# Order of the first block's pool scans on VectorE, and an early silu on ScalarE, in a two-layer encoder kernel

### What does this kernel compute?

```
shift, scale, gate = split(silu(c) @ ada_w + ada_b)
h = rmsnorm(x, pre_g) * (1 + scale) + shift
a, g_a, u, v_b, g_b, q, k, v_c, g_c, z_lr, g_m = split(h @ w_in)
y_a = pool_scale * ((trailing_mean(a, window 2/4/8/16 per group) - a) @ pool_w) * silu(g_a)
y_b = spatial gating of u, v_b * silu(g_b)
y_c = rmsnorm(gated linear attention of q, k, v_c) * silu(g_c)
m   = sum_i sigmoid(gm_i) * (y_i @ w_o_i)
x   = x + gate * rmsnorm(m @ w_out, post_g)
```

### What does the change do?

In layer 0 VectorE now takes the scan and difference of items 0 to 3 (all of block 0) by the end of its second step, ahead of the result of item 0 and of the normalisation of the first late tile. The order of everything else, and layer 1, stay. ScalarE runs a silu on one column at the end of the squares and inverse roots of block 0, and the square of tile 8, which writes the same scratch tile, waits for it.

```diff
@@ act_x0_sq
+            if t == 8:
+                act.wait_ge(*at("P0.silu", 0))
@@ act_head
+            act.wait_ge(*at("P0.sq", 0, 7))
+            act.activation(out=junk0[:, 0:1], in_=epsc, func=AF.Silu).then_inc(*ev("act_P0", "P0.silu", 0))
             act_x0_mod(act, 0, (0, 1))
             act_x0_mod(act, 0, (4, 5))
@@ ahead of dve_A
+        def a_steps(l):
+            for step in range(22):
+                if step >= 2:
+                    yield 2, step - 2
+                if step < 20:
+                    yield "x", step
+                    for i in {1: (1, 2, 3), 2: (), 3: ()}.get(step, (step,)) if l == 0 else (step,):
+                        yield 0, i
@@ dve_A
-            for _, s, it in steps(20, (2, 0)):
-                if s is None:
-                    continue
+            for s, it in a_steps(l):
                 bi, g = AITEMS[it]
                 c0, Wd, tl = BLOCKS[bi]
-                if s == 0:
+                if s == "x":
                     if l == 0:
                         dve_late(dve, it)
                     elif it < 5:
                         dve_Ostep(dve, 0, NTILE + it)
+                elif s == 0:
                     ab, w = (abuf if bi < 4 else abS)[g], POOL_W[g]
```

### What does the profiler show before the change?

One profiled execution on the slowest core, in us unless ns is written; L12 is line 12 of the kernel. 1 busy time (PEld: TensorE's weight loads), 2 busy tenths in 40 slices (PEclk: granted clock), 3 DMA queues, 4 the chain that ended last, 5 costly groups with the idle time before them and its releaser, 6 DMA issues.

```text
span 1607.3 us, 28019 instructions; the slowest of 8 cores (1602.8 to 1607.3 us)
## 1 busy us (share of the span) xinstructions
PE 1480.2 (92%) x8722; PEld 728.6 (45%) x8722; DVE 867.0 (54%) x1597; ACT 636.7 (40%) x1487; POOL 358.3 (22%) x432
## 2 busy tenths in 40 slices
PE   1688999998999999999778999999989999999997
PEld 1244454555444444544333444445544444444443
DVE  1266666767434443444778747667763343434365
ACT  3363415666332222222655362366653222222244
POOL 2020013665110101010443001245531010100036
PEclk9799999999999999999999999999999999999999
DMA  9937405233844647153954032422285013403056
GB/s 186 200 57 103 56 1 76 41 49 65 128 51 69 80 66 92 27 80 65 242 199 86 1 53 37 60 37 48 50 133 71 2 24 43 58 9 53 1 205 228
DMA packets 160720, 125.93 MB, mean 78 GB/s; under 512 B 63508, under 2 KB 149092, under 8 KB 160576
## 3 DMA queue, kind: packets, MB, share of 16 engines
q0 software_dynamic: 85584, 61.71, 29.5%
q1 hardware_dynamic: 74992, 62.43, 14.0%
HBM read 152.92 MB, written 19.78 MB: 107 GB/s over the span
## 4 chain that ended last, share of the span: by engine, by line
PE 77%; DVE 9%; ACT 5%; issue 5%; DMA 3%; POOL 1%; DVEq 0%; ACTq 0%; POOLq 0%; SPq 0%
PE bank L352 71%; DMA arena<-ada_w 3%; DVE arena L1426 1%; PE bank L652 1%; DVE arena L1438 1%; DVE arena L1323 1%; PE bank L654 1%; PE bank L660 1%; DVE arena L1410 1%; DVE arena L1446 1%; ACT arena L916 1%; DVE arena L1459 1%; DMA arena<-arena 1%; DVE arena L1176 1%; ACT arena L913 1%
## 5 line engine op out<-in xcount | busy, mean ns | idle before, releaser
L352 PE MATMUL bank<-arena 128*128 128x512 bf16 (+3 forms) x7552 | 1378.3, 341 | 13.9 <-DMA arena<-ada_w 5.6
L352 PEld LDWEIGHTS bank<-arena 128*128 128x128 bf16 (+1 forms) x7552 | 632.0, 98 | 705.3 <-issue 33.1
L1392 DVE TENSOR_TENSOR arena<-bank,arena 128x512 f32<-128x512 f32 (+1 forms) x240 | 142.8, 598 | 319.5 <-PE bank L352 304.3
L970 ACT ACTIVATE arena<-bank 128x512 f32<-128x512 f32 (+1 forms) x240 | 125.3, 523 | 445.5 <-DVE arena L1399 218.1
L1656 POOL TENSOR_TENSOR arena<-arena 128x1024 f32<-128x1024 f32 (+1 forms) x34 | 85.4, 2512 | 156.8 <-DVE arena L1410 88.0
L1572 POOL TENSOR_SCALAR arena<-arena 128x256 bf16<-128x256 f32 x120 | 108.7, 922 | 38.5 <-DVE arena L1354 38.4
L1295 DVE TENSOR_TENSOR arena<-arena,bank 128x512 bf16<-128x512 bf16 (+1 forms) x80 | 46.0, 592 | 65.9 <-ACT bank L881 65.9
L1499 POOL DMA_DIRECT2D arena<-w_oa x8 | 6.1, 764 | 325.4 <-PE bank L352 317.6
L881 ACT ACTIVATE bank<-bank 128x512 f32<-128x512 f32 (+1 forms) x80 | 39.5, 509 | 72.3 <-PE bank L352 72.2
L1438 DVE SCALAR_TENSOR_TENSOR arena<-bank,arena 128x512 f32<-128x512 f32 (+1 forms) x68 | 47.9, 745 | 34.4 <-ACT arena L1017 34.4
L1514 POOL DMA_DIRECT2D arena<-w_in x22 | 19.7, 899 | 177.6 <-PE bank L352 135.0
(11 more groups left out here) (147 smaller groups left out, 1134.2 us busy)
## 6 DMA issues: line engine op xcount, KB each, us to landing
arena<-w_in POOLq DMA_DIRECT2D x22, 1024.0 KB, 15.7
arena<-xin SPq DMA_DIRECT2D x32, 512.0 KB, 10.9
arena<-ada_w POOLq DMA_DIRECT2D x12, 1024.0 KB, 22.6
arena<-w_in POOLq DMA_DIRECT2D x24, 512.0 KB, 15.7
x1s<-arena SPq DMA_DIRECT2D x16, 512.0 KB, 4.8
arena<-x1s SPq DMA_DIRECT2D x16, 512.0 KB, 6.1
y<-arena SPq DMA_DIRECT2D x16, 512.0 KB, 3.8
arena<-w_oc POOLq DMA_DIRECT2D x8, 512.0 KB, 9.2
```

The source lines that it names most:

```text
L352: ins = pe.matmul(out, lhsT=lhs(k), rhs=rhs(k), start=(k == 0), stop=(k == n - 1))
L970: act.activation(out=gsg[i][:, 0:Wd], in_=banks[bank("M.g", l, dm, bi, i)][:, 0:Wd], func=AF.Sigmoid).then_inc(*ev("act_M", "M.sig", l, dm ...
L1392: dve.tensor_tensor(out=t_, in0=p, in1=gsg[i][:, 0:Wd], op=ALU.mult).then_inc(*ev("dve_M", "M.mul", l, dm, bi, i))
```

### How fast was the old version?

| | |
|---|---|
| median of three runs | 1609.61 us |
| lowest run | 1608.41 us |
| profiled execution | 1608.82 us |
| span of its slowest core (core 1) | 1607.3 us |
| spans of the eight cores | 1602.8 to 1607.3 us |
| TensorE busy | 1480.2 us (92%) |
| VectorE busy | 867.0 us (54%) |
| ScalarE busy | 636.7 us (40%) |
| GpSimd busy | 358.3 us (22%) |
| TensorE busy, 66.3 to 78 us | 7.86 of 11.7 us, granted clock 0.98 |
| TensorE busy, 78 to 93 us | 12.17 of 15 us, granted clock 0.84 |
| TensorE busy, 93 to 123 us | 27.30 of 30 us, granted clock 0.97 |
| TensorE busy, 147 to 800 us | 633.53 of 653 us, granted clock 0.99 |

### What did the forecast say?

In layer 0's pool stage no engine was taken as full; TensorE's waits set the time. Stops of 6.57 us less 2.1 left, plus 1.4 us of clock, gave 5.9 us: 1603.8 us, range 1601.0 to 1607.0.

### Faster or slower?

The edit hardly moved the run time (-0.27%).

The changed kernel takes 1605.56 us (median of 15 runs) against 1609.13 us. The ratio of the two is 0.9973, interval 0.9965 to 0.9981: about 4.3 us or 0.27% faster, inside the predicted range, at some three quarters of the predicted gain of 5.9 us. The ratio leaves out the runs in which one die was held at a lower clock (five after, one before) and the medians do not, so it gives 4.3 us where they differ by 3.6.

The account below looks back on a forecast made before the run.

Parts of the forecast that it names:

- VectorE's order: Layer 0's pool stage: third and fourth scans, moved ahead, fill VectorE's idle time; block 2's last transposes come 6.2 us earlier.
- The table load: ScalarE at 68.27 us: loses a 1.28 us load, so block 1's last modulation ends near 75.9 us instead of 77.2.
- The clock term: TensorE behind its first stop: sixteen matmuls take 5.05 us against 3.6 us soon after; 1.4 us counted as won.
- The sum: Counted on TensorE in layer 0's pool stage: 6.57 us of stops less 2.1 left, plus 1.4 us of clock, is 5.9.
- Passing the lead on: Behind 93 us TensorE is nearly full and passes the lead on to the end; later weight loads have slack.
- a late transfer: Case against: a later transfer absorbs the head start while early scans and ScalarE's wait cost time; kernel about 1611 us.

### Why was the prediction right in its direction and its path, and too large in its sum?

It said 1603.8 us, in a range of 1601.0 to 1607.0, and 5.9 us faster. Measured were 1605.56 us and 4.3 us faster (ratio 0.9973, interval 0.9965 to 0.9981); a second set of runs gave 0.9979 (0.9969 to 0.9988).

**The main cause.** In layer 0's pool stage VectorE's third and fourth scans stood, in its fixed order, behind the normalisation of late tiles, which waited for ScalarE and GpSimd, although their inputs lay ready. TensorE stood still for 3.84, 1.22 and 1.51 us behind that. With the four scans of the first block taken at once, one stop of 2.18 us is left, and the kernel is 4.3 us faster. With that order alone, and ScalarE's table load where it was, the kernel is at a ratio of 0.9986; with the early silu alone it is at 0.9998, no measurable difference (intervals 0.9975 to 0.9997 and 0.9988 to 1.0008). At the transposes of the pool history, late in the stage, the order alone is 4.1 us ahead in the mean of the cores, the silu alone 0.5, both together 5.4. The silu pays only once the order has made ScalarE the one that TensorE waits for: then its 1.28 us reach TensorE in full. In the time of the whole kernel the order alone and the whole change can't be told apart for certain, as the intervals of 0.9986 and 0.9973 overlap.

**VectorE's order.** The scans were to fill idle time and leave the first pool result at 70.3 us; it came at 70.51. The first projection of block 1 was to start at 76.1 us behind a stop of 2.1: it started at 75.74 behind 2.18. The scan of item 4 was forecast for 79.2 us and ran at 79.33. So far right. From there VectorE was to go round in 4.46 us per item as before and to leave the last transposes of block 2 waiting until about 84 us, 6.2 us earlier. The wait is gone, but the round took 5.44 us (scans at 79.33 and 84.77 us), TensorE came to the transposes only at 84.76 us, and the projections behind them started 5.3 us earlier on the slowest core of each profile (21.33 us behind the stage's first whole projection instead of 26.59). The lower clock did this, as below: with the stop filled with matmuls the round was 4.47 us. Both scans had a part: with the third alone moved, the first stop was already down to 2.18 us, but a wait of 1.40 us stood again ahead of block 2's transposes, since GpSimd copies the carry of item 3, and issues a weight transfer, before it makes the inverse root of tile 10.

**The table load.** It was to take 1.28 us off ScalarE's packed chain and so off TensorE's stop. Right: with the load put back, block 1's first projections started 11.19 us behind the stage's first whole projection instead of 9.90. The Trainium skill, "ScalarE: Activation LUTs", section "What ACT_TABLE_LOAD costs", gives a load as about 1283 ns, and the trace agrees with 1.28 us. The same section adds a drain of about 1380 ns to each switch. No such time shows here: the early load starts at 33.79 us, when the activation ahead of it has just ended (33.57 us and 0.21 us long), and the silu follows it at 35.09 us; the load put back costs 1.3 us in all. The measurement decides.

**The clock term.** The sum counted 1.4 us of clock as won back, although it left a stop of 2.1 us in the same place, and put no loss of clock against that one. This step failed. The shorter stop of 2.18 us was followed by the lower level of the clock (1.2 instead of 2.4 GHz) as well: a granted clock of 0.72 of full in the first 2.2 us behind it and of 0.50 from 76.7 to 79.7 us, and 5.30 us for a pair of projections that takes 3.62 at full clock, on all eight cores in one profile and on five of eight in another. With nine throwaway matmuls laid into the stop the pair took 3.61 us, and the fifth product came 17.0 us behind the stage's first whole projection instead of 18.7; so the fall followed from the stop. The lead at the history was near the forecast of 5.9 us all the same, 5.4 and 5.9 us in two profiles. That was in part luck, as the clock gave something elsewhere: on four of the eight cores the kernel before lost a further 1.1 us between the fifth and the seventh product (the seventh at 34.4 us behind the first whole projection, against 33.3 on the others), which the sum had left out, and on three cores of the second profile the changed kernel went through its stop of 2.18 us with no fall. With the stop filled the lead at the history was 6.8 us.

**Passing the lead on.** "TensorE is nearly full and passes the lead on" failed in part. Of the 5.4 us at the history 3.8 were left at the last matmul, and of 5.9 in the second profile 3.6: 1.6 and 2.3 us were given back, where the kernel before took 1474.5 and 1474.4 us for that way. It was the clock, and neither waiting nor a late transfer: on that way TensorE was idle for 64.2 and 65.6 us, against 65.2 us in the kernel before, but its granted clock was 0.990 in the mean instead of 0.996, and no stop on it was ended by a transfer. One place is known, and is worth somewhat less than half of it: on half the cores the projections behind a stop of 1.7 to 2.0 us, right behind the history, took 5.2 or 5.3 us, where they took 3.61 us behind a stop of 1.7 to 1.9 us on every core of the kernel before. Why the same stop is followed by a fall in one kernel and not in the other stays open. The Trainium skill, "TensorE: Matmul & The Clock Gate", section "Part 1: The HAM clock gate", says that the monitor that sets TensorE's clock runs freely and does not restart with the kernel; that the fall depends on where the stop lies in the monitor's rhythm would fit, but no run here shows it. The three variants whose stage was 1 to 2 us longer or shorter (the scan order alone, only the third scan moved, and the filled stop) had this fall on two cores of 24, and still the order alone gave back 2.0 us.

### What carries over to other kernels?

When an engine's fixed order puts ready work behind a wait for another engine, move the ready work ahead and read from the trace who ends the wait next: here a 1.28 us table load was worth nothing until the scans were moved, and all of its 1.28 us at TensorE's next stop afterwards. A stop that is made shorter need not give the clock back: count clock as won only where no stop is left. That the rows of the kernel before show a stop of the same length at full clock is no proof, as its stop of 1.68 us cost nothing there and was followed by a lower clock on half the cores of the changed kernel. A lead in an early stage is not the kernel's gain; compare it on all cores at the end as well.

### What did the runs show of the hardware?

- Stops of TensorE of 2.18 us and even of 1.69 us were followed by a stretch at the lower clock, at a price of about 1.7 us. Whether they are differs between cores and runs of one program: behind the stop of 2.18 us on five of eight cores in one profile and on eight of eight in another.
- More matmuls made the stage faster: nine matmuls of no use in a stop of 2.18 us brought the fifth product 1.7 us forward.
- TensorE can lose a lead without waiting longer: from the history to the last matmul it was idle for the same time within about 1 us and took 1.6 and 2.3 us more, at a mean granted clock of 0.990 instead of 0.996.
- Part of the lead was lost in steps: the way from the history to stage B's gating took near 57.8, 59.5 or 61.2 us, with one of the 64 cores in all eight profiles between them (58.9).
